# Reordering ScalarE's and VectorE's queues around the normalised tiles, the first attention scores and the per-layer gates of a two-layer trunk

### Which function is being tuned?

```python
for i in range(DEPTH):                                   # DEPTH = 2
    h = rmsnorm(x, norm_mix[i])
    proj = h @ w_in[i]
    q, k, v, cglu, sc_b, sc_c, sc_h, gates = jnp.split(proj, offs, axis=-1)
    y_a = window_attention(q, k, v, attn_sinks[i], bias) @ w_attn_out[i]
    ca, cb = jnp.split(cglu, 2, axis=-1)
    c = ca * jax.nn.sigmoid(cb)
    c = causal_dwconv(c, conv_dw[i]) + conv_dw_bias[i]
    c = jax.nn.silu(layernorm(c, conv_ln_gain[i], conv_ln_bias[i]))
    y_b = c @ w_conv_out[i]
    y_c = (sc_b * causal_dwconv(sc_c * sc_h, sc_conv[i])) @ w_sc_out[i]
    g = jax.nn.sigmoid(gates.reshape(b, s, N_BRANCH, d))
    mix = g[:, :, 0] * y_a + g[:, :, 1] * y_b + g[:, :, 2] * y_c
    x = x + mix @ w_mix_out[i]
    h2 = rmsnorm(x, norm_ffn[i])
    x = x + (jax.nn.silu(h2 @ w_ffn_gate[i]) * (h2 @ w_ffn_up[i])) @ w_ffn_down[i]
    gate = jax.nn.sigmoid(rmsnorm(x, norm_ple[i]) @ w_ple_gate[i])
    x = x + (p[i] @ w_ple[i]) * gate
return rmsnorm(x, norm_final)
```

### What was edited?

Only the order of instructions in the queues changes, and no instruction is added or left out.

- First sum of squares, layer 0: VectorE makes the second chunk's low half before the last addition of the sum; TensorE's mean-square matmul moves from ahead of strip 2 to the middle of it.
- Normalised tiles, both layers: ScalarE rounds four tiles, then the fourth chunk, then applies the second gate and rounds the other four tiles. VectorE reads the second gate's strip early and makes the fourth chunk's low half after the fifth tile; the fifth chunk's low half comes ahead of the third raw product.
- Attention: Exp's table is loaded ahead of the copy of the last q strip; four convolution products move behind the first exponentials; the first copy of transposed probabilities moves ahead of the second exponentials.
- Per-layer embedding: the leftover rounding of a chunk moves behind four copies of p's product; one chunk's rounding moves from the sixth to behind the eighth (last) gate.

```diff
@@ -450,10 +450,11 @@
             for L in range(DEPTH):
 
                 for s in range(1, 2 * DT):
-                    if s == 2:
+                    if s == 2 and L > 0:
                         mean_square(L * 3)
                     strip(L, s, DT * s, u_src if s < 2 * UNITS else h_src, DT,
-                          ready=scaled_ready(L * 3) if s == 2 * UNITS else None)
+                          ready=scaled_ready(L * 3) if s == 2 * UNITS else None,
+                          amid=(lambda: mean_square(0)) if s == 2 and L == 0 else None)
 
 
                 def turn_k():
@@ -664,8 +665,8 @@
                 act.wait_ge(ms_ready, q + 1)
                 nc.scalar.activation(rstd[:, :], psum[4][:, 0:SEQ], ACT.Sqrt, bias=eps[:, :]).then_inc(std_ready, 1)
 
-            def round_h(q):
-                for t in range(DT):
+            def round_h(q, tiles):
+                for t in tiles:
                     act.wait_ge(hf_ready, q // 3 * DT + t + 1)
                     copy(h_hi[:, t, :], hf[:, t % 4, :]).then_inc(hhi_ready, 1)
 
@@ -735,15 +736,17 @@
 
                 root(L * 3)
                 raw_activate(0, 0, ACT.Sigmoid)
-                round_h(L * 3)
+                round_h(L * 3, range(0, DT // 2))
                 round_chunk(L, AHEAD - 1)
+                raw_activate(1, 2, ACT.Sigmoid)
+                round_h(L * 3, range(DT // 2, DT))
                 for t in range(DT):
                     if t >= UNITS:
                         activate(t, 2 * t, ACT.Sigmoid, 2 * (t - 2) + 1)
-                    elif t > 0:
-                        raw_activate(t, 2 * t, ACT.Sigmoid)
                     if t > 0:
                         after_chunk(t - 1)
+                        if t == 1:
+                            raw_activate(2, 4, ACT.Sigmoid)
                         conv_products(CGLU_PRODUCTS * t)
                 before_qkv = CGLU_PRODUCTS * (DT - 1)
                 before_sc = before_qkv + QKV_PRODUCTS * (KT + QT // 2)
@@ -764,6 +767,8 @@
                 for s in range(2 * KT + QT):
                     if s == 2 * KT - 1:
                         kv_out()
+                    if s == 2 * KT + QT - 1:
+                        nc.scalar.activation(unused[:, :], eps[:, :], ACT.Exp)
                     if s >= 2 * KT:
                         g = S0["qkv"] + s
                         wait_strip(act, L, g)
@@ -773,8 +778,8 @@
                         k_out()
                     if s % 2:
                         after_chunk(C0["qkv"] + s // 2 - 1)
-                        conv_products(before_qkv + QKV_PRODUCTS * (s // 2 + 1))
-                nc.scalar.activation(unused[:, :], eps[:, :], ACT.Exp)
+                        if s < 2 * KT + QT - 1:
+                            conv_products(before_qkv + QKV_PRODUCTS * (s // 2 + 1))
                 def exponentials(t):
                     r = t % 2
                     act.wait_ge(sm_ready, L * QT + t + 1)
@@ -807,10 +812,13 @@
                         round_attn(j - 2)
                     if j == 0:
                         exponentials(0)
+                        conv_products(before_sc)
                     after_chunk(C0["sc"] + j - 1)
+                    if j == 1:
+                        copy_probs(0)
                     if 0 < j < QT:
                         exponentials(j)
-                    if 0 <= j - 1 < QT:
+                    if 1 <= j - 1 < QT:
                         copy_probs(j - 1)
                     conv_products(before_sc + SC_PRODUCTS * j + SC_PRODUCTS // 2)
                     for s in (2 * j, 2 * j + 1):
@@ -978,12 +986,13 @@
                     strip_added("down_b")(t)
                     unscaled_high(t, G_PLE, h_hi)
                     square(L * 3 + 2, t)
-                for c in range(done, DT * FB // BPC - 1):
-                    after_chunk(C0["down_b"] + c)
                 for t in range(DT):
                     s = S0["ple"] + t
                     wait_strip(act, L, s)
                     copy(qm[:, t, :], psum[s % BANKS][:, 0:SEQ]).then_inc(bank_read[s % BANKS], 1)
+                    if t == 3:
+                        for c in range(done, DT * FB // BPC - 1):
+                            after_chunk(C0["down_b"] + c)
                     if t == PLE_AHEAD - 1:
                         root(L * 3 + 2)
                 after_chunk(C0["down_b"] + DT * FB // BPC - 1)
@@ -1004,7 +1013,7 @@
                         square(L * 3 + 3, t - 1)
                     if t == 3:
                         after_chunk(C0["ple_gate"])
-                    if t == 5:
+                    if t == DT - 1:
                         after_chunk(C0["ple_gate"] + 1)
 
                 for t in (DT - 2, DT - 1):
@@ -1091,9 +1100,9 @@
             nc.vector.tensor_tensor(qm[:, 4:6, :], qm[:, 4:6, :], qm[:, 6:8, :], ALU.add).then_inc(sq0_added, 1)
             dve.wait_ge(sq0_added, 2)
             nc.vector.tensor_tensor(qm[:, 0:2, :], qm[:, 0:2, :], qm[:, 4:6, :], ALU.add).then_inc(sq0_added, 1)
+            low_chunk(0, 1)
             dve.wait_ge(sq0_added, 3)
             nc.vector.tensor_tensor(sqsum[:, :], qm[:, 0, :], qm[:, 1, :], ALU.add).then_inc(sqsum_ready, 1)
-            low_chunk(0, 1)
             low_chunk(0, 2)
             dve.wait_ge(prm_in, 16)
             dve.wait_ge(sinks_in, 16)
@@ -1120,11 +1129,13 @@
                 raw_gate(0, 0)
                 normalise_tiles(L * 3, L, G_MIX, range(0, DT // 2))
                 raw_product(cv[:, 0, CPAD:], 0, 1, 0)
-                normalise_tiles(L * 3, L, G_MIX, range(DT // 2, DT))
                 raw_gate(1, 2)
+                normalise_tiles(L * 3, L, G_MIX, range(DT // 2, DT // 2 + 1))
                 low_chunk(L, AHEAD - 1)
+                normalise_tiles(L * 3, L, G_MIX, range(DT // 2 + 1, DT))
                 raw_product(cv[:, 1, CPAD:], 1, 3, 1)
                 raw_gate(2, 4)
+                low_chunk(L, AHEAD)
                 raw_product(cv[:, 2, CPAD:], 2, 5, 2)
 
                 def after_chunk(c):
@@ -1167,7 +1178,7 @@
                 for t in range(DT):
                     if t >= UNITS:
                         gate_product(cv[:, t, CPAD:], t, 2 * t + 1)
-                    if t > 0:
+                    if t > 1:
                         after_chunk(t - 1)
                     taps(min(CGLU_TAPS * t, CGLU_DONE) if t < DT - 1 else CGLU_DONE)
                 for j in range((2 * KT + QT) // 2):
```

### Where does the old version spend its time?

How to read it: one execution, slowest core, us unless ns; L and a number is a source line. 1 busy time by engine, 2 the same in 40 slices (tenths; PEclk the granted TensorE clock), 3 DMA queues, 4 the chain that set the end, 5 groups by cost and what they waited for, 6 DMA issues and landing times.

```text
span 1126.3 us, 17900 instructions
## 1 busy us (share of the span) xinstructions
PE 1104.6 (98%) x7106; PEld 997.0 (89%) x7106; DVE 813.9 (72%) x1209; ACT 682.7 (61%) x1049; POOL 348.1 (31%) x319
## 2 busy tenths in 40 slices
PE   8899999999999999999989999999999999999997
PEld 8899899888898889889989989988888988998997
DVE  7987997898766554555799789878977665545554
ACT  6778875755746443445676788766475554434464
POOL 0787335874001000001129763468530100000011
PEclk9999999999999999999999999999999999999999
DMA  9564335555555545555545534355555555555541
GB/s 360 200 238 155 125 139 176 198 189 189 194 187 184 188 152 200 187 186 178 185 150 175 179 134 149 127 191 203 191 196 187 182 177 187 173 187 184 182 150 38
DMA packets 29346, 201.40 MB, mean 179 GB/s; under 512 B 3520, under 2 KB 3712, under 8 KB 5840
## 3 DMA queue, kind: packets, MB, share of 16 engines
q1 hardware_dynamic: 27648, 195.38, 49.7%
q0 software_dynamic: 1088, 4.74, 1.2%
q10 hardware_dynamic: 528, 0.15, 0.1%
HBM read 199.19 MB, written 3.69 MB: 180 GB/s over the span
## 4 chain that ended last, share of the span: by engine, by line
PE 90%; DVE 4%; ACT 3%; issue 1%; DMA 1%; SPq 0%; DVEq 0%
PE bank L393 16%; PE bank L395 16%; PE bank L394 15%; PE bank L355 13%; PE bank L356 13%; PE bank L357 13%; ACT w_hi L644 1%; DMA w_raw<-in_wstream 1%; DVE w_lo L1039 1%; PE bank L501 1%; PE bank L569 1%; PE bank L491 1%; PE bank L480 0%; PE bank L533 0%; ACT probs L785 0%
## 5 line engine op out<-in xcount | busy, mean ns | idle before, releaser
L1039 DVE TENSOR_TENSOR w_lo<-w_raw,w_hi 128x2048 fp32r<-128x2048 f32 x183 | 427.0, 2337 | 167.5 <-ACT w_hi L644 167.3
L644 ACT ACTIVATE w_hi<-w_raw 128x2048 fp32r<-128x2048 f32 (+1 forms) x185 | 350.7, 1899 | 112.5 <-DMA w_raw<-in_wstream 112.4
L1524 POOL TENSOR_TENSOR pacc<-pacc,cprod 128x256 f32<-128x256 f32 x224 | 251.6, 1123 | 124.9 <-ACT cprod L644 98.4
L355 PE MATMUL bank<-h_hi,w_hi 128*128 128x256 f32 x800 | 231.3, 289 | 6.4 <-issue 6.4
L356 PE MATMUL bank<-h_lo,w_hi 128*128 128x256 f32 x800 | 227.6, 284 | 0.0
L357 PE MATMUL bank<-h_hi,w_lo 128*128 128x256 f32 x800 | 227.3, 284 | 0.0
L393 PE MATMUL bank<-w_hi,h_hi 128*128 128x512 f32 x576 | 226.7, 394 | 0.0
L395 PE MATMUL bank<-w_hi,h_lo 128*128 128x512 f32 x576 | 224.5, 390 | 0.0
L394 PE MATMUL bank<-w_lo,h_hi 128*128 128x512 f32 x576 | 224.3, 389 | 0.0
L355 PE MATMUL bank<-act_hi,w_hi 128*128 128x256 f32 x608 | 173.7, 286 | 4.0 <-ACT qm L644 1.1
L356 PE MATMUL bank<-act_lo,w_hi 128*128 128x256 f32 x608 | 172.0, 283 | 0.0
(11 more groups left out here) (168 smaller groups left out, 1377.3 us busy)
## 6 DMA issues: line engine op xcount, KB each, us to landing
w_raw<-in_wstream SPq DMA_DIRECT2D x183, 1024.0 KB, 4.9
rel_bias_rows<-rel_bias_by_distance POOLq DMA_DIRECT2D x1, 2560.0 KB, 16.6
bias<-rel_bias_rows POOLq DMA_DIRECT2D x1, 1536.0 KB, 8.3
xs<-in_x SPq DMA_DIRECT2D x2, 512.0 KB, 5.6
w_raw<-in_wstream SPq DMA_DIRECT2D x2, 512.0 KB, 6.5
out_y<-xs SPq DMA_DIRECT2D x4, 256.0 KB, 2.4
zacc<-in_p POOLq DMA_DIRECT2D x2, 256.0 KB, 3.6
prms<-in_prm SPq DMA_DIRECT2D x1, 328.0 KB, 10.0
```

The lines of the kernel that those rows point to most:

```text
L355: nc.tensor.matmul(o, wh, hi, start=first, stop=False, skip_group_check=True)
L644: return nc.scalar.activation(o, i, ACT.Identity, **kw)
L1039: nc.vector.tensor_tensor(w_lo[:, slot, :], w_raw[:, slot, :], f32(w_hi[:, slot, :]), ALU.subtract).then_inc(lo_ready, 1)
L1524: nc.gpsimd.tensor_tensor(o, a, cprod[:, n % PROD_RING, :], ALU.add).then_inc(pool_step, 1)
```

### How long did it take before?

| what | value |
|---|---|
| median of 3 runs | 1128.34 us (1128.27 to 1128.82) |
| profiled execution | 1128.1 us, its span 1126.3 us |
| TensorE matmul busy | 1104.6 us (98%) |
| VectorE busy | 813.9 us (72%) |
| ScalarE busy | 682.7 us (61%) |
| GpSimd busy | 348.1 us (31%) |
| mean granted TensorE clock | 0.995 |

### What was expected?

TensorE, busy 98% of the span, sets the time, so only its standstills can be won: 3.8 + 4.1 + 2.4 + 1.1 - 0.4 = 11.0 us, less 0.7 us for new small waits; 1118.0 us, range 1116.0 to 1121.0.

### Faster or slower?

The edit hardly moved the run time (-0.45%).

The changed kernel took 1122.84 us (median of 5 runs, 1122.49 to 1124.48) against 1128.27 us before: a ratio of 0.9955, 95% interval 0.9944 to 0.9965. It is faster by 5.4 us, about half of the 10.3 us that the prediction had put down.

A forecast was written before the change was run, and what follows sets the result against it.

The forecast's parts named there:

- The fourth chunk and the clock: Normalised tiles, both layers: TensorE's standstills at the low half and the clock fall after go; 3.8 us, then 4.1 us won.
- The step that failed: Whole span: gains sum to 11.0 us, only 0.7 us left for new small waits; VectorE needs 5.3 us per chunk, TensorE 5.8.
- Transposed probabilities: Attention, both layers: the 1.6 us wait goes as the copy leaves its place behind exponentials; VectorE's chain allows 1.2 us each.
- The copies of p's product: Per-layer embedding: TensorE's wait of 0.6 us in each layer for these copies goes, 1.1 us in all.
- The rounding behind the last gate: Per-layer embedding: the moved rounding delays the last two tiles for layer 1 and costs about 0.4 us.
- The sum at the start: First sum of squares, layer 0: the change only moves a wait ahead of the fourth chunk and wins nothing.

### Why the prediction had the direction right and the size wrong

The change makes the kernel 5.4 us faster, and not the 10.3 us that were forecast. TensorE no longer stands still at the fourth chunk (4.0 us in layer 0, 2.4 us in layer 1), and no longer works at the lower clock level (0.50, that is 1.2 GHz) after it. But much of that gain is lost again, because TensorE then waits 2.3 and 1.3 us for ScalarE's copies of k and v, and ScalarE is held by the pace of GpSimd's additions of convolution products. With the fourth-chunk part of the change alone the kernel took 1126.33 us, only 1.8 us less than before; the other 3.5 us come from the parts in attention and in the per-layer embedding. With three instead of four of these products per chunk up to the short convolution, and four instead of three in it, both waits for the copies are gone and the changed kernel takes 1119.09 us; the kernel before with the same numbers of products takes 1129.35 us and wins nothing. Point by point, where a lead is the time by which the changed kernel's TensorE starts the same matmul sooner:

- **The fourth chunk and the clock: right as far as the next station.** Forecast were 3.8 us in layer 0 and 4.1 us in layer 1. From 29 to 37 us TensorE ran 25 matmuls before and 61 after; 36 matmuls at about 0.12 us are 4.3 us, and the clock stays at 1.00 in both layers. The bank of strip 7 was read at 33.5 us, against 33.3 us forecast. New waits for a later chunk's low half took 0.3 us in layer 0 and 0.6 us in layer 1 of it. When the strips of k and v begin, the lead is 63.4 - 60.2 = 3.2 us in layer 0, and in layer 1, with all that was won before it, 616.0 - 610.8 = 5.2 us.
- **The step that failed: that this gain reaches the end.** The prediction left 0.7 us for new small waits, and the waits for the copies of k and v alone measured 3.7 us. It compared only VectorE's 5.3 us per chunk with TensorE's 5.8 us. It did not ask what else stands in ScalarE's queue between the gates and the copies of k and v. There, the wait for GpSimd was already to be read before the change: ScalarE waited 9.1 us for GpSimd's additions between 45 and 76 us, and its copies of k and v began at 72.61 us. After the change they begin at 72.88 us, because nothing in the change makes GpSimd faster. In layer 0 the lead at the transposes of k was 0.6 us; with three products per chunk it was 78.2 - 74.8 = 3.4 us, close to the forecast. The two new waits are the larger part of the 4.9 us by which the forecast gain was too large.
- **The new wait could not be moved away.** With the copies of k and v ahead of four products the wait for them fell to 0.5 us, and TensorE stood still ahead of the first scores for 1.2 and 1.7 us instead, until VectorE's taps were done, which stood behind ScalarE and so behind GpSimd; the time, 1123.58 us, did not fall. What limits this stretch is the number of products per chunk, not the place of the copies.
- **Transposed probabilities: right mechanism, too large.** Forecast were 1.2 us in each layer. The waits of 1.6 us for the copy went, but TensorE then waited 1.0 us in each layer for the low half of attention's result, where it had waited 0.3 us in both layers together. From the transposes of k to the feed-forward's mean square the lead grew from 0.6 to 264.5 - 263.0 = 1.5 us in layer 0 and from 3.6 to 817.3 - 812.9 = 4.4 us in layer 1: 0.9 and 0.8 us, about 0.7 us less in all than forecast.
- **The copies of p's product: right.** Forecast were 1.1 us in all, and two waits of 0.6 us are gone.
- **The rounding behind the last gate: right in the wait, not seen in the time.** A cost of 0.4 us was forecast. The wait for the last tiles of layer 1 rose from 1.0 to 1.8 us, and with that rounding alone put back it was 1.3 us, so about 0.5 us of it is the rounding's. The time with it put back was 1123.04 us, no less than the changed kernel's.
- **The sum at the start: right within 0.3 us.** TensorE's wait for the second chunk's low half, at 17 us, is 1.05 us before and 1.26 us after.

### What carries over to other kernels?

When a standstill of the busiest engine is removed, look for the next place where another engine hands over to it, and ask whether that engine comes sooner as well; an engine that is paced by a third one does not, however much sooner the first arrives. A wait that costs nothing today (here ScalarE's 9.1 us for GpSimd) is the next limit once the slack ahead of it is used up. Here the cure was less work per step (1119.09 us), not another place in the same queue (1123.58 us).

### What did the runs show of the hardware that was not expected?

**GpSimd's pace hangs on VectorE's long subtractions.** An addition of 128 x 256 takes 0.75 us in most places, but about one in each chunk takes 2.6 us. From the chain that ended last in the changed kernel (start us, us, what):

```profile
39.78 0.75 POOL pacc L1535
...
40.67 2.60 POOL pacc L1535
...
45.16 0.76 POOL pacc L1535
...
46.05 2.61 POOL pacc L1535
```

and VectorE's timeline in the same stretch:

```profile
40.18 2.49 DVE L1048 TENSOR_TENSOR w_lo<-w_raw,w_hi 128x2048 fp32r<-128x2048 f32 x1
...
45.48 2.58 DVE L1048 TENSOR_TENSOR w_lo<-w_raw,w_hi 128x2048 fp32r<-128x2048 f32 x1
```

An addition that starts during a subtraction of 128 x 2048 ends 0.6 us after it: 40.67 + 2.60 = 43.27 us against 40.18 + 2.49 = 42.67 us, and 48.66 against 48.06 us. In the changed kernel 56 of the 240 additions start so, and each of them ends 0.59 to 0.61 us after its subtraction; the other 184 take 0.72 to 0.90 us. So four products cost about 5.4 us (40.67 to 46.05 us), nearly the whole of a chunk's 5.8 us of TensorE. The Trainium skill says under "SBUF — State Buffer", section "Who interferes with whom", that a VectorE instruction with two SBUF inputs contends with a GpSimd instruction that reads SBUF, that the contention is an exclusive lock, and that the order of issue decides which of the two blocks. The trace agrees: both inputs of the subtraction lie in SBUF, and the late addition takes 2.60 us instead of 0.75 us. No run here took the subtractions away to see GpSimd's pace without them.

**The same standstill is followed by a fall of the clock in one run and not in another.** After the 2.3 us wait for the copies of k and v the changed kernel's clock stayed at 1.00 from 74 to 78 us, and 37 matmuls ran. In the kernel with the fourth-chunk part alone, after a wait of 2.3 us as well, it was 0.68:

```profile
74.00:78.00 4.00, 4.00 (x26) 4.00 (x25) 4.00 (x7) 2.84 (x4) 3.66 (x5) 0.68 0.24 100
```

26 matmuls instead of 37, at 0.12 us each, are 1.3 us. With the last gate's rounding put back it was 0.61 there. Shorter standstills differ in the same way: the 1.5 us wait for the last tiles of layer 1 was followed by a clock of 1.00 in the changed kernel (17 matmuls from 566 to 568 us), and by 0.50 in the kernel with the copies of k and v ahead of four products:

```profile
566.00:568.00 2.00, 2.00 (x11) 2.00 (x11) 2.00 (x2) 1.97 (x3) 0.00 (x0) 0.50 0.03 8
```

The changed kernel's own runs differ by as much: 1122.49 to 1122.84 us at a mean clock of 0.998, 1123.99 and 1124.48 us at 0.997 and 0.995. What decides it was not settled.
